# Attention rows on TensorE: scores of row t+1 issued ahead of the transposes of row t

**Profile.** The page is one execution under the profiler, slowest core; times in us unless marked ns, Lnnn a source line. Parts: engine busy times, 40 slices in busy tenths (PEclk is TensorE's granted clock), DMA queues, the critical chain, the costliest instruction groups (busy, mean ns, idle before and its releaser), DMA issues.

```text
span 3298.3 us, 35192 instructions
## 1 busy us (share of the span) xinstructions
PE 2831.9 (86%) x13183; PEld 2241.0 (68%) x13198; DVE 1642.0 (50%) x2184; ACT 795.1 (24%) x1269; POOL 110.8 (3%) x124
## 2 busy tenths in 40 slices
PE   5528998797999999996899999999967999999784
PEld 4406666575777777775788888888845777776563
DVE  5672444434545544446444443445454666656533
ACT  3224434212111111113111111011132334333411
POOL 0330000000000000000000000000000000000000
PEclk9759999798999999998999999999988999999887
DMA  5101111032334333331322222222223122212112
GB/s 198 64 0 64 52 51 38 33 121 102 140 127 150 138 129 129 137 138 68 128 77 88 76 76 87 78 76 76 76 81 139 64 65 65 67 64 65 40 51 102
DMA packets 49394, 290.69 MB, mean 88 GB/s; under 512 B 6336, under 2 KB 6464, under 8 KB 19392
## 3 DMA queue, kind: packets, MB, share of 16 engines
q0 software_dynamic: 14544, 105.91, 9.5%
q1 hardware_dynamic: 15872, 110.61, 9.5%
q10 hardware_dynamic: 18928, 73.48, 6.2%
HBM read 248.03 MB, written 33.55 MB: 85 GB/s over the span
## 4 chain that ended last, share of the span: by engine, by line
PE 74%; DVE 15%; ACT 4%; issue 3%; DMA 2%; ACTq 0%; DVEq 0%; SPq 0%
PE PB L226 12%; PE PB L228 12%; PE PB L227 12%; PE OBB L226 7%; PE OBB L228 7%; PE OBB L227 7%; PE OBB L847 5%; PE PB L807 4%; PE TBB L761 4%; DVE cacc L666 2%; PE PB L289 1%; DVE small L1011 1%; DMA xs<-A 1%; DVE V L1345 1%; DVE PT L1035 1%
## 5 line engine op out<-in xcount | busy, mean ns | idle before, releaser
L226 PE MATMUL PB<-HH,WH 128*128 128x512 f32 x1520 | 598.7, 394 | 54.9 <-DVE HL L352 25.5
L227 PE MATMUL PB<-HL,WH 128*128 128x512 f32 x1520 | 596.4, 392 | 0.0
L228 PE MATMUL PB<-HH,WL 128*128 128x512 f32 x1520 | 595.9, 392 | 0.0
L226 PE MATMUL OBB<-HH,WH 128*128 128x512 f32 x992 | 402.8, 406 | 11.7 <-DVE WL L242 11.7
L228 PE MATMUL OBB<-HH,WL 128*128 128x512 f32 x992 | 389.7, 393 | 0.0
L227 PE MATMUL OBB<-HL,WH 128*128 128x512 f32 x992 | 388.7, 392 | 0.0
L226 PEld LDWEIGHTS PB<-HH,WH 128*128 128x128 f32 x1520 | 288.8, 190 | 121.0 <-issue 33.7
L228 PEld LDWEIGHTS PB<-HH,WL 128*128 128x128 f32 x1520 | 288.4, 190 | 60.7
L227 PEld LDWEIGHTS PB<-HL,WH 128*128 128x128 f32 x1520 | 288.9, 190 | 60.0
L242 DVE TENSOR_TENSOR WL<-RAW,WH 128x2048 fp32r<-128x2048 f32 x101 | 230.7, 2285 | 84.2 <-DMA WH<-units 51.9
L953 ACT ACTIVATE E<-PB,small 128x128 f32<-128x128 f32 (+3 forms) x192 | 142.3, 742 | 333.8 <-DVE small L1014 293.2
(11 more groups left out here) (264 smaller groups left out, 3581.6 us busy)
## 6 DMA issues: line engine op xcount, KB each, us to landing
WH<-units POOLq DMA_DIRECT2D x85, 1024.0 KB, 5.0
RAW<-units SPq DMA_DIRECT2D x85, 1024.0 KB, 4.7
gs<-units ACTq DMA_DIRECT2D x16, 1024.0 KB, 4.8
gu<-gs ACTq DMA_DIRECT2D x16, 1024.0 KB, 3.9
RAW<-gu SPq DMA_DIRECT2D x16, 1024.0 KB, 4.8
WH<-gu POOLq DMA_DIRECT2D x16, 1024.0 KB, 5.1
xs<-A ACTq DMA_DIRECT2D x3, 4096.0 KB, 15.2
XR<-xs ACTq DMA_DIRECT2D x2, 4096.0 KB, 12.8
```

Of the source, the lines that this page charges most:

```text
L226: first = pe.e.matmul(out, wh, xh, start=start, stop=False)
L227: pe.e.matmul(out, wh, xl, start=False, stop=False)
L228: return pe.e.matmul(out, wl, xh, start=False, stop=stop), first
```

**Starting point.**

| what | value |
|---|---|
| time, median of 3 | 3305.14 us (3303.95 to 3306.03) |
| profiled execution, its own time | 3299.93 us |
| its span | 3298.3 us |
| TensorE matmul busy | 2831.9 us (86%) |
| VectorE busy | 1642.0 us (50%) |
| ScalarE busy | 795.1 us (24%) |
| granted TensorE clock, mean | 0.938 |
| chain that ended last | PE 74%, DVE 15%, ACT 4%, issue 3%, DMA 2% |
| forgetting attention, 300 to 590 us | PE busy 201.51 us of the first 220, 57.37 of the last 70 |
| differential attention, seven heads in the loop, 2525 to 3075 us | PE busy 502.90 of 550 us, granted clock 0.97 |
| its last head, 3075 to 3165 us | PE busy 59.09 of 90 us, granted clock 0.77 |

**Task.**

```python
def forgetting_attention(q, k, v, fg_logit):          # first block, head width 64
    ...
    for start in range(0, S, Q_BLOCK):
        ...
        s = jnp.einsum('bqhd,bkhd->bhqk', qb, kb).astype(jnp.float32) * ATT_SCALE
        s = s + cum[:, :, start:end, None] - cum[:, :, None, :end]
        ...
        p = jax.nn.softmax(s, axis=-1).astype(vb.dtype)
        outs.append(jnp.einsum('bhqk,bkhd->bqhd', p, vb))
...
def diff_attention(q, k, v, lam):                     # second block, two softmaxes of one head
    ...
        sc = jnp.einsum('bqhtd,bkhtd->bhtqk', q_i.astype(jnp.float32), kf) * scale
        p = jax.nn.softmax(jnp.where(mask, sc, neg), axis=-1)
        w = p[:, :, 0] - lam * p[:, :, 1]
        return jnp.einsum('bhqk,bkhe->bqhe', w, vf)
```

**Change tried.** In `attend_pe`, which issues TensorE's instructions of both attentions, the scores of row t+1 are issued between the projections and the transposes of row t, and no longer between the transposes (and, in the forgetting attention, the sums of squares for the next pair's norms) and the product with the values. The scores still wait for both exponentials of row t, which read the same banks. The instructions are the same in kind and number, and the other engines' orders stay as they were.

```diff
@@ attend_pe @@
                 projections(t)
                 if t == 0:
                     pe.e.wait_ge(act_done, at_mark(pe, "act", "vt1", i))
+                if t + 1 < NB:
+                    scores(t + 1)
                 turn(t)
                 if forget and more:
                     for x, h in ended(plan, t, "qk"):
                         square_sums(pe, x, h, i)
                         last_evac[0] = f"r{x}{h}"
-                if t + 1 < NB:
-                    scores(t + 1)
                 values(t)
             projections(NB)
```

**Outcome.** Run time went up by 0.61%.

The changed kernel takes 3323.68 us (median of 4, 3322.64 to 3326.24); the kernel before, beside it, 3304.55 us (3299.2 to 3306.03). The ratio is 1.0061, with a 95% interval of 1.0049 to 1.0074: slower by 19.1 us.

The account below looks back on a forecast made before the run. The prediction took TensorE to set the pace in the attentions, with the last head bound by latency. Looped heads, last head and forgetting attention summed as 22 - 4 + 2 = +20 us, giving 3323 us, range 3308 to 3338.

Parts of the forecast that it names:

- The main term: Seven looped heads of the differential attention: copies no longer covered by scores in rows 0 to 4, 3.2 us per head, +22 us.
- the other two terms: Last head of the differential attention, about -4 us, and the forgetting attention, +2 us.
- Rows 5 and 6 of these heads: Looped heads: row 5's product already waits for the copy, row 6's copies start late; nothing added or counted.
- the strongest case for no loss: Scores absorb row 6's joined-weight waits and the forgetting attention's late copies: about 3297 us; chances 0.07 faster, 0.15 no change.
- The last head of the differential attention: Without projections: scores cover the joining (1.0 to 1.9 us a row), copies (0.6 to 0.9) come out, about -4 us.
- The forgetting attention: Its exposed copies +10, projections waiting for the norms' banks +2, shorter transpose waits -10: +2 us.
- the exposed copies in the looped pairs: Forgetting attention: half of the copies hide behind the first matrix's product; +0.3 us in each of 32 rows, +10.
- The +2 us for projections that wait for the norms' banks: Forgetting attention: projections wait longer for the norms' banks, +2 us.
- the other side: Forgetting attention: transposes that waited up to 3.1 us for late copies come later and wait less, -10 us.

**Why the prediction was right.**

The time was forecast at 3323 us, with 3308 to 3338 as the range, and is 3323.68 us. The main term was right in mechanism and too small; the other two terms were off, one of them in sign, and the errors partly offset each other. So the direction was reasoned, and that the total came within 1 us was in part luck.

**The main cause of the outcome.** In the old order TensorE made the next row's scores while VectorE copied the transposed blocks. In the new order it has nothing between the transposes and the product with the values, and waits for the copy in every row: 47.6 us in 56 waits in the seven looped heads of the differential attention (all but the last of its eight), where it was 13.4 us in 14. Of the 34.2 us more, 11.6 us in row 6 only take the place of a wait for the joined weights; 22.6 us are new idle time. With the new order in these heads alone the kernel took 3335.75 us, 32.3 us more than before; with the new order everywhere else it took 3291.17 us, 12.3 us less. That it is the copies was shown by doubling them in these heads: the old order then took 26.0 us more and the new one 47.5 us more (each set against the kernel before that ran beside it), so the gap between the orders grew from 19.1 to 40.6 us. Of this growth of 21.5 us some 15 are read off rows 0 to 4 at full clock, and the rest was not separated from a lower granted clock. And with three matmuls of the projections put behind the transposes in rows 0 to 5 of these heads, the stretch from transposes to values' product stayed within 0.02 us in rows 1 to 4, as a stretch set by VectorE must. That scores ahead of the transposes cost something by themselves, copies aside, can explain little: with one of the two score matrices left behind the transposes, a row from its scores to its product took no longer than its matmuls (3.22 us), and the projections ahead of scores are 0.09 us longer, which is 0.5 us of the 4.2 us that a head lost.

**The looped heads: forecast 3.2 us a head and 22 us in all.** The waits of rows 0 to 4 are 0.39, 0.52, 0.65, 0.78 and 0.87 us, 3.2 us a head: as forecast. But a head at full clock went from 76.70 to 80.90 us, by 4.2 us. The term was mis-sized by what goes with a wait and is not counted in it. In row 3 the distance to the values' product grew by 0.86 us and the wait is 0.78 or 0.79; the projections ahead of scores take 5.66 us where those ahead of transposes took 5.57, in six rows; and what follows a product that had to wait starts 0.04 to 0.05 us later. Together this is 1.0 us a head, and the seven heads lost 30.1 us instead of 22.

**Rows 5 and 6 of these heads: nothing forecast, nothing found.** In row 5 the product already waited for late copies in the old order, and the distance from what follows the projections to the product went from 3.77 to 3.68 us. In row 6 the wait for the joined weights, 1.7 us seven times, did vanish from the profile, yet the distance from the projections to the product is 7.64 us against 7.68. The wait had moved to the copies (1.66 us), which VectorE reaches only after other work. The prediction had named, as the strongest case for no loss, that this wait would be a gain; this is why that didn't come about.

**The last head of the differential attention: forecast -4 us, found +0.8 in one execution and about -2.3 in four others.** In the profiled execution it took 79.3 us against 78.5. In the four other runs with the new order there (the one with all but the looped heads changed, and the three that edit the looped heads of the changed kernel) it took 76.4 to 76.9 us; in the two other runs with the old order, 78.8 and 79.3. So the gain exists, and it is smaller than forecast. The waits for the joined weights in rows 2 to 6 were 18.7 us in all; in their place the scores wait 11.9 us for the exponentials, which is 6.8 us less. But the copies came out in all of rows 0 to 6, 5.0 us together, and not only where the joining is covered.

The profiled execution of the changed kernel lost even this, and the run with only one score matrix behind the transposes in the looped heads shows where. Its last head has the same instructions in the same order, and both ran at the lower level of the clock, 1.2 GHz, from row 2 on; they reached the product of row 5 at 49.9 and 50.1 us of the head. From there the one took 29.4 us more and the other 26.9. The product of row 5, changed kernel and then that run:

```profile
3155.67 2.90 PE L847 MATMUL OBB<-vt,PT 128*128 128x128 f32 x12 [0.78 <-DVE PT L1035]
```

```profile
3168.11 1.58 PE L847 MATMUL OBB<-vt,PT 128*128 128x128 f32 x12 [0.78 <-DVE PT L1038]
```

And the windows (stretch, length, busy of PE, PEld, DVE, ACT, POOL, granted clock, DMA), of the changed kernel, then of that run, then one of before:

```profile
3105.00:3115.00 10.00, 9.39 (x52) 7.35 (x53) 3.18 (x14) 5.51 (x11) 0.00 (x0) 1.00 0.01 2
...
3125.00:3135.00 10.00, 6.49 (x27) 4.11 (x25) 5.24 (x12) 2.97 (x8) 0.00 (x0) 0.50 0.00 0
3135.00:3145.00 10.00, 6.53 (x24) 4.30 (x25) 5.72 (x13) 3.00 (x7) 0.00 (x0) 0.50 0.00 0
3145.00:3155.00 10.00, 7.28 (x26) 4.56 (x26) 5.04 (x10) 3.22 (x7) 0.00 (x0) 0.50 0.01 2
3155.00:3159.00 4.00, 2.90 (x12) 2.64 (x12) 2.06 (x6) 1.10 (x2) 0.00 (x0) 0.50 0.00 0
```

```profile
3137.30:3147.30 10.00, 6.62 (x27) 4.11 (x25) 5.07 (x12) 2.94 (x8) 0.00 (x0) 0.50 0.00 0
3147.30:3157.30 10.00, 6.40 (x24) 4.17 (x24) 5.72 (x13) 3.01 (x7) 0.00 (x0) 0.50 0.00 0
3157.30:3167.30 10.00, 7.39 (x26) 4.70 (x26) 5.04 (x10) 3.22 (x7) 0.00 (x0) 0.50 0.01 2
...
3168.00:3180.00 12.00, 6.35 (x43) 4.65 (x43) 9.33 (x17) 4.64 (x9) 0.00 (x0) 1.00 0.00 0
```

```profile
3110.00:3120.00 10.00, 6.25 (x30) 4.05 (x28) 6.02 (x13) 3.17 (x8) 0.00 (x0) 0.66 0.00 0
```

The granted clock of the changed kernel stays at 0.50 for these 34 us; in the other run it is 1.00 from the product of row 5 on, and the matmuls that follow are shorter too (the transposes of row 6 take 0.94 us against 1.70). In the window of before it is 0.66 on average, and so at the upper level for a part.

The Trainium skill, "TensorE: Matmul & The Clock Gate", Part 1, says that the clock is throttled by default and that activity of the engine releases it. The rows agree as far as they go: with projections, TensorE busy 9.39 of 10 us, the granted clock is 1.00, and in the rows without them, with 6.49 of 10, it is 0.50. Which execution gets the upper level for which stretch wasn't settled here.

**The forgetting attention: forecast +2 us, found about -7.** Its three looped pairs (all but the last of four) went from 267.2 to 258.0 us, in every profiled run with the new order there (257.7 to 258.0) against every one with the old (267.1 to 269.0). The step that failed is the exposed copies in the looped pairs, counted at +0.3 us a row: no wait of the product with the values for a copy is listed there, as that product starts on the first matrix, whose copy was done before the transposes of the second. The +2 us for projections that wait for the norms' banks are 1.2 us, in three waits. What was right is the other side. Transposes that come later find VectorE free. TensorE's waits in the three looped pairs, before and after:

```profile
PE TBB L761 <- DVE PT L1035: 19.8, 24, 2.4
```

```profile
PE TBB L761 <- DVE PT L1035: 13.2, 24, 0.8
```

The longest, in row 5, was 2.36 us, because VectorE was in its 2.29 us of preparing weights; here it runs beside the scores, and the wait is 0.57 us. VectorE and TensorE in row 5, before:

```profile
529.24 0.82 PE L761 MATMUL TBB<-con,E 128*128 128x128 f32 x6
...
529.47 2.29 DVE L242 TENSOR_TENSOR WL<-RAW,WH 128x2048 fp32r<-128x2048 f32 x1
...
531.68 1.02 DVE L1035 COPY PT<-TBB 128x512 f32<-128x512 f32 x2
...
532.42 0.87 PE L761 MATMUL TBB<-con,E 128*128 128x128 f32 x6 [2.36 <-DVE PT L1035]
```

And after:

```profile
524.17 1.77 PE L807 MATMUL PB<-kT,qT 64*128 64x512 f32 x8
...
524.31 2.29 DVE L242 TENSOR_TENSOR WL<-RAW,WH 128x2048 fp32r<-128x2048 f32 x1
...
526.76 0.82 PE L761 MATMUL TBB<-con,E 128*128 128x128 f32 x6
...
527.40 1.02 DVE L1035 COPY PT<-TBB 128x512 f32<-128x512 f32 x2 [0.80 <-PE TBB L761]
528.15 0.88 PE L761 MATMUL TBB<-con,E 128*128 128x128 f32 x6 [0.57 <-DVE PT L1035]
```

Of the 9.2 us, 6.6 us are these shorter waits. The third pair, at a granted clock of 1.00 on both sides, gained 2.1 us; the first two, at 0.98 and 1.00 against 0.97 and 0.98, gained 3.4 and 3.6. That the 2.6 us left over are the clock was read from this and not tested.

The last pair of the forgetting attention went the other way: 82.5 us against 80.1, and 81.2 to 84.6 us in all five runs with the new order there against 80.1 to 82.1 in the three with the old. The scores need the exponentials of both matrices, and the transposes of the first matrix need only its own; with no projections to fill the time, the scores that now stand ahead wait. The prediction had no term for this. TensorE's waits in the last pair, before and then after:

```profile
PE TBB L761 <- DVE PT L1035: 13.7, 6, 3.1
```

```profile
PE PB L807 <- ACT E L953: 14.3, 6, 3.0
PE TBB L761 <- DVE PT L1035: 7.1, 8, 2.5
```

**The sum.** Forecast 22 - 4 + 2 = 20 us. By stages the two profiled executions show 30.1 + 0.8 - 9.2 + 2.4 = 24.1 us, the medians 19.1. The forecast total was hit by errors of opposite sign: 8 us too little loss in the looped heads and, in this execution, 5 us too much gain in the last head, against 9 us too little gain in the forgetting attention. The 5 us between the stages and the medians lie within the spread of single executions (3299.2 to 3306.03 us before).

**What to carry to other kernels.**

An engine that hands a tile to another and needs it back should have independent work behind the hand-over, not ahead of it. Count, per hand-over, the wait and what goes with it: here the loss came to almost a third more than the new waits in the profile (4.2 us a head against 3.2). The same move can pay where the other engine is late at the hand-over: look, stage by stage, at who is late before moving work, since here one edit lost 32 us in the looped heads of one attention and won 12 us in the rest, and with the old order kept in those heads the kernel took 3291 us. Even in that rest the last pair of the forgetting attention lost a little in every run; leaving the old order there too was not tried. Filler has a price of its own: half of an interleaved pair of matmuls costs the whole, and a projection's tail held back delays whoever empties its bank.

**What the runs showed of the hardware that was not expected.**

- Matmuls on partitions 0 to 63 and on 64 to 127, issued in turn into different banks, overlap fully: eight in 1.35 us, and four of one kind alone in 1.34 us. Splitting them raised TensorE's busy time of a head from 71.41 to 79.54 us.
- Here the waits that the profile shows in front of the groups were less than what the new order cost: 3.2 us of new waits a head went with a head longer by 4.2 us at the same granted clock of 1.00.
- The same head, with the same instructions in the same order, stood at a granted clock of 0.50 for 34 us in one execution and for some 30 us in another. The product of twelve matmuls that came just then took 2.90 us in the one and 1.58 us in the other, and the head ended 2.4 us apart.
